# Two expert groups interleaved by halves of a weight unit instead of whole units

### Which function is being tuned?

```python
def hier_moe(h, w_route_group, b_route_group, w_route_expert, b_route_expert,
             w_e_gate, w_e_up, w_e_down):
    ...
    combine = jnp.sum(jax.nn.one_hot(expert_id, N_EXPERTS, dtype=f32) * gate_w[..., None], axis=1)
    y = jnp.zeros((B * S, D), f32)
    for e in range(N_EXPERTS):
        he = jax.nn.silu(t @ w_e_gate[e]) * (t @ w_e_up[e])
        y = y + combine[:, e:e + 1] * (he @ w_e_down[e]).astype(f32)
    return y.reshape(B, S, D).astype(h.dtype)
```

### What does the change do?

The list now holds halves. 24 dense halves stand alone ahead, and 72 dense halves and 96 small ones are then mixed evenly. In the dense group the gate and up of expert 3 come ahead of the down matrix of expert 2; the high and low parts of expert 3's hidden state are made behind the last half of that down matrix. ScalarE and VectorE split one half ahead at each half, and the addition of a dense down half to `x` follows the split at that half. What an engine does per unit stays, behind the second half. The stream's order in the loads follows the list.

```diff
-def _moe_units():
-    large = [(kind, e, q) for kind, e in _stages(0, EPG, False) for q in range(4)]
-    small = [(kind, e, q) for kind, e in _stages(EPG, 2 * EPG, True) for q in range(4)]
-    alone = 11
+def _moe_halves():
+    large = [(kind, e, q, k) for kind, e in _stages(0, EPG, True) for q in range(4) for k in range(2)]
+    small = [(kind, e, q, k) for kind, e in _stages(EPG, 2 * EPG, True) for q in range(4) for k in range(2)]
+    alone = 24
     rest = len(large) - alone
     mixed = sorted([((2 * i + 1) * len(small), 0, v) for i, v in enumerate(large[alone:])] +
                    [((2 * i + 1) * rest, 1, v) for i, v in enumerate(small)])
...
# TensorE
-            def down(u, k, banks):
-
-                for hf_ in range(2):
-                    sub = 2 * u + hf_
-                    pe.wait_ge(s_lo, sub + 1)
-                    if k:
-                        pe.wait_ge(sem("s_me_dn"), 2 * (k - 1) + hf_ + 1)
-                    for b in range(2):
-                        o = banks[:, hf_, b * S:(b + 1) * S]
...
+            def down(sub, k, o):
+
+                pe.wait_ge(s_lo, sub + 1)
+                if k >= 2:
+                    pe.wait_ge(sem("s_me_dn"), k - 1)
+                for b in range(2):
+                    ob = o[:, b * S:(b + 1) * S]
...
# ScalarE (VectorE the same, with low_large)
-            for n, (kind, e, q) in enumerate(MOE):
+            for n, (kind, e, q, k) in enumerate(MOE):
                 j = e // EPG - 1
-                after = MOE[n - 1] if n else None
-                ahead(U_MOE + n)
-                if after == ("U", EPG - 1, 3):
+                split(2 * U_MOE + n + RING)
+                if n and MOE[n - 1] == ("D", EPG - 2, 3, 1):
                     high_large(EPG - 1)
+                if k == 0:
+                    continue
+                after = MOE[n - 2] if n > 1 else None
...
# VectorE
+            def folded_large(n, q, k):
+
+                xs = x[:, 4 * q + 2 * k:4 * q + 2 * k + 2, :].rearrange("p a b -> p (a b)")
+                dve.wait_ge(s_sub, 2 * U_MOE + n + 1)
+                V.tensor_tensor(xs, xs, pm[:, k, :], ALU.add).then_inc(sem("s_me_dn"), 1)
...
-                if kind == "D":
-                    for hf_ in range(2):
-                        xs = x[:, 4 * q + 2 * hf_:4 * q + 2 * hf_ + 2, :].rearrange("p a b -> p (a b)")
-                        dve.wait_ge(s_sub, 2 * u + hf_ + 1)
-                        V.tensor_tensor(xs, xs, pm[:, hf_, :], ALU.add).then_inc(sem("s_me_dn"), 1)
...
+                if kind == "D" and e < DENSE:
+                    folded_large(n, q, k)
```

More of the change, by code:

```diff
@@ L83, in _moe_units @@
                    [((2 * i + 1) * rest, 1, v) for i, v in enumerate(small)])
-    others = [(kind, e, q) for kind, e in _stages(2 * EPG, NEXP, True) for q in range(4)]
+    others = [(kind, e, q, k) for kind, e in _stages(2 * EPG, NEXP, True) for q in range(4) for k in range(2)]
     return large[:alone] + [v for _, _, v in mixed] + others
-MOE = _moe_units()
+MOE = _moe_halves()
 MOE_AT = {v: n for n, v in enumerate(MOE)}
+assert MOE[MOE_AT["D", EPG - 2, 3, 1] + 1][1] >= EPG
 THIRD_AFTER = [("U", 2 * EPG), ("U", 2 * EPG + 1), ("U", 2 * EPG + 2), ("G", 3 * EPG - 1)]
-assert MOE[MOE_AT["U", EPG - 1, 3] + 1][1] >= EPG
 DRAM_AT = {"G": 0, "U": 4, "D": 8}
@@ L304, in program @@
         ST_DV = {}
-        for kind, e, q in MOE:
+        for kind, e, q, half_ in MOE:
             i = e - EPG
-            if 0 <= i < EPG:
+            if half_ and 0 <= i < EPG:
                 told = {("G", 2): [("halves", i - 1)] if i else [], ("G", 3): [("gate", i)], ("U", 3): [("hidden", i)]}.get((kind, q), [])
@@ L387, in _ @@
                 rows = matrix.rearrange("p (t c) -> p t c", t=4 if kind == "D" else KT)
[L388 to L397, removed]
+                if kind == "D" and e < DENSE:
+                    src = rows[:, :, 512 * q + S * k:512 * q + S * (k + 1)]
+                elif kind == "D":
+                    src = rows[:, 2 * k:2 * k + 2, 512 * q:512 * (q + 1)]
+                elif e < DENSE:
+                    src = rows[:, SUB * k:SUB * (k + 1), P * q:P * (q + 1)]
+                else:
+                    src = rows[:, 4 * q + 2 * k:4 * q + 2 * k + 2, :]
+                load(2 * U_MOE + n, src)
             loads(2 * U_AB, N_SUBS)
@@ L812, in _ @@
                 token_rows(b)
-            def column(u, o, first=False):
-                for hf_ in range(2):
[L818 to L821, removed]
-            def down(u, k, banks):
-                for hf_ in range(2):
-                    sub = 2 * u + hf_
-                    pe.wait_ge(s_lo, sub + 1)
-                    if k:
-                        pe.wait_ge(sem("s_me_dn"), 2 * (k - 1) + hf_ + 1)
-                    for b in range(2):
-                        o = banks[:, hf_, b * S:(b + 1) * S]
[L832 to L865, removed]
+            def column(sub, hf_, o, first=False):
+                if first:
+                    pe.wait_ge(sem("s_hlo"), 4 + 2 * hf_ + 2)
+                half(o, sub, 0, 0, h_hi, h_lo, [SUB * hf_ + t for t in range(SUB)],
+                     [hf_ == 0 and t == 0 for t in range(SUB)], [hf_ == 1 and t == SUB - 1 for t in range(SUB)])
@@ new lines, in down @@
+            def down(sub, k, o):
[4 more added lines that the diff above has]
+                    ob = o[:, b * S:(b + 1) * S]
+                    for t in range(4):
+                        w = slice((2 * t + b) * P, (2 * t + b + 1) * P)
+                        T.matmul(ob, w_hi[:, sub % RING, w], hed_hi[:, t, :], start=t == 0, stop=False)
+                        T.matmul(ob, w_hi[:, sub % RING, w], hed_lo[:, t, :], start=False, stop=False)
+                        ins = T.matmul(ob, w_lo[:, sub % RING, w], hed_hi[:, t, :], start=False, stop=t == 3)
+                ins.then_inc(s_sub, 1)
@@ new lines, in packed @@
+            def packed(sub, hf_, out_ap, src_hi, src_lo, k0, first, last):
+                pe.wait_ge(s_lo, sub + 1)
+                for r in range(2):
+                    k = k0 + 2 * hf_ + r
+                    w = slice(4 * r * P, 4 * (r + 1) * P)
+                    T.matmul(out_ap, src_hi[:, k, :], w_hi[:, sub % RING, w], start=k == first, stop=False)
+                    T.matmul(out_ap, src_hi[:, k, :], w_lo[:, sub % RING, w], start=False, stop=False)
+                    ins = T.matmul(out_ap, src_lo[:, k, :], w_hi[:, sub % RING, w], start=False, stop=k == last)
+                ins.then_inc(s_sub, 1)
@@ new lines, in stacked @@
+            def stacked(sub, hf_, out_ap, both, k0, first, last):
+                pe.wait_ge(s_lo, sub + 1)
+                for r in range(2):
+                    k = k0 + 2 * hf_ + r
+                    w = slice(4 * r * P, 4 * (r + 1) * P)
+                    if k == first:
+                        T.matmul(out_ap, both[:, k, :], w_hi[:, sub % RING, w], start=True, stop=False)
+                    ins = T.matmul(out_ap[0:64], both[:, k, 0:64], w_lo[:, sub % RING, w], start=False, stop=False)
+                    if k != first:
+                        ins = T.matmul(out_ap, both[:, k, :], w_hi[:, sub % RING, w], start=False, stop=k == last)
+                ins.then_inc(s_sub, 1)
@@ L945, in turned_small, with large_half @@
                 ins.then_inc(sem("s_me_tr"), 1)
[L947 to L951, removed]
+            def large_half(kind, e, q, k):
+                sub = 2 * U_MOE + MOE_AT[kind, e, q, k]
+                if q == 0 and k == 0:
+                    if kind == "G" and e:
                         pe.wait_ge(sem("s_me_sg"), e)
-                    if kind == "U":
+                    if kind == "U" and e:
                         pe.wait_ge(sem("s_me_up"), e)
[L955 to L958, removed]
+                    if kind == "D":
+                        pe.wait_ge(sem("s_me_he"), e + 1)
+                        if e == 0:
+                            pe.wait_ge(sem("s_gat"), 8)
                 if kind == "G":
-                    column(u, gp[:, q // 2, q % 2 * S:(q % 2 + 1) * S], e == 0 and q == 0)
+                    column(sub, k, gp[:, q // 2, q % 2 * S:(q % 2 + 1) * S], e == 0 and q == 0)
                 elif kind == "U":
-                    column(u, (gp[:, 2, :], pm[:, 4, :])[q // 2][:, q % 2 * S:(q % 2 + 1) * S])
+                    column(sub, k, (gp[:, 2, :], pm[:, 4, :])[q // 2][:, q % 2 * S:(q % 2 + 1) * S])
                 else:
-                    down(u, 4 * e + q, pm[:, 0:2, :])
+                    down(sub, 8 * e + 2 * q + k, pm[:, k, :])
+                if k == 0:
+                    return
                 if (kind, e) == ("G", 0) and q < 2:
@@ L973, in large_unit, with small_half @@
                     gather_two(1)
-            def small_unit(kind, e, q):
-                u, i = U_MOE + MOE_AT[kind, e, q], e - EPG
+            def small_half(kind, e, q, k):
+                sub, i = 2 * U_MOE + MOE_AT[kind, e, q, k], e - EPG
+                first = q == 0 and k == 0
```

(45 more changed lines are left out.)

### What does the profiler show before the change?

The page is one execution under the profiler, slowest core; times in us unless marked ns, Lnnn a source line. Parts: engine busy times, 40 slices in busy tenths (PEclk is TensorE's granted clock), DMA queues, the critical chain, the costliest instruction groups (busy, mean ns, idle before and its releaser), DMA issues.

```text
span 3229.5 us, 57006 instructions
## 1 busy us (share of the span) xinstructions
PE 3004.9 (93%) x22340; PEld 2786.6 (86%) x22340; DVE 2088.2 (65%) x2928; ACT 1536.8 (48%) x2106; POOL 88.1 (3%) x113
## 2 busy tenths in 40 slices
PE   6989999987988988999799999999997899999998
PEld 6978888875977776777699999999997899999998
DVE  5766666665466667888757766776675555555544
ACT  4444444433355555667645544544453444444443
POOL 0000000000000000000000000000001000000000
PEclk9999999997999999999899999999998899999999
DMA  5433333312477877899544444444442455555554
GB/s 194 146 99 117 117 123 119 116 59 58 144 228 249 259 250 250 311 329 340 192 141 144 146 143 142 151 147 144 144 159 80 150 181 177 181 182 179 178 183 137
DMA packets 232518, 548.16 MB, mean 170 GB/s; under 512 B 17280, under 2 KB 99456, under 8 KB 232320
## 3 DMA queue, kind: packets, MB, share of 16 engines
q1 hardware_dynamic: 230240, 539.54, 51.8%
q0 software_dynamic: 1936, 5.64, 0.7%
q10 hardware_dynamic: 144, 0.19, 0.0%
HBM read 540.05 MB, written 2.10 MB: 168 GB/s over the span
## 4 chain that ended last, share of the span: by engine, by line
PE 63%; issue 26%; DVE 8%; ACT 3%; POOL 0%; DVEq 0%; ACTq 0%; POOLq 0%
PE gp L490 17%; PE gp L491 17%; PE gp L492 17%; PE pm L554 3%; DVE arena L2009 2%; PE pm L542 2%; DVE w_lo L1817 1%; ACT w_hi L1255 1%; PE pm L532 1%; DVE arena L1841 1%; DVE h_both L1829 0%; PE pm L1181 0%; POOL arena L418 0%; PE pm L657 0%; PE pm L738 0%
## 5 line engine op out<-in xcount | busy, mean ns | idle before, releaser
L1817 DVE TENSOR_TENSOR w_lo<-stage,w_hi 128x1024 fp32r<-128x1024 f32 x1018 | 1233.3, 1223 | 704.0 <-ACT w_hi L1255 693.5
L1255 ACT ACTIVATE w_hi<-stage 128x1024 fp32r<-128x1024 f32 x1018 | 1064.7, 1055 | 839.0 <-PE gp L492 621.4
L490 PE MATMUL gp<-h_both,w_hi 128*128 128x256 f32 x4432 | 1297.6, 293 | 50.4 <-DVE h_both L1829 23.1
L491 PE MATMUL gp<-h_both,w_hi 128*128 128x256 f32 x4432 | 1258.8, 284 | 0.0
L492 PE MATMUL gp<-h_both,w_lo 128*128 128x256 f32 x4432 | 1258.3, 284 | 0.0
L490 PEld LDWEIGHTS gp<-h_both,w_hi 128*128 128x128 f32 x4432 | 854.9, 193 | 77.1 <-DVE h_both L1829 25.9
L491 PEld LDWEIGHTS gp<-h_both,w_hi 128*128 128x128 f32 x4432 | 855.6, 193 | 2.6 <-issue 1.7
L492 PEld LDWEIGHTS gp<-h_both,w_lo 128*128 128x128 f32 x4432 | 854.5, 193 | 0.0
L490 PE MATMUL gp<-y_both,w_hi 128*128 128x256 f32 x978 | 286.3, 293 | 18.3 <-issue 7.3
L491 PE MATMUL gp<-y_both,w_hi 128*128 128x256 f32 x978 | 280.3, 287 | 0.0
L492 PE MATMUL gp<-y_both,w_lo 128*128 128x256 f32 x978 | 280.2, 286 | 0.0
(11 more groups left out here) (507 smaller groups left out, 3507.1 us busy)
## 6 DMA issues: line engine op xcount, KB each, us to landing
stage<-in_stream SPq DMA_DIRECT2D x1018, 512.0 KB, 4.3
x<-in_x SPq DMA_DIRECT2D x4, 512.0 KB, 6.1
arena<-c POOLq DMA_DIRECT2D x16, 128.0 KB, 2.2
out<-arena SPq DMA_DIRECT2D x4, 512.0 KB, 2.6
arena<-in_lora POOLq DMA_DIRECT2D x8, 192.0 KB, 3.4
arena<-arena POOLq DMA_DIRECT2D x16, 64.0 KB, 2.6
c<-in_c POOLq DMA_DIRECT2D x1, 896.0 KB, 5.0
c<-in_c SPq DMA_DIRECT2D x1, 704.0 KB, 12.9
```

The lines of the kernel that those rows point to most:

```text
L490: T.matmul(o, w_hi[:, slot, w], hi[:, k, :], start=first[t], stop=False)
L491: T.matmul(o, w_hi[:, slot, w], lo[:, k, :], start=False, stop=False)
L1255: A.activation(w_hi[:, slot, :], stage[:, k, :], ACT.Copy).then_inc(s_hi, 1)
L1817: V.tensor_tensor(w_lo[:, slot, :], stage[:, sub % SLOTS, :], w_hi[:, slot, :].bitcast(F32), ALU.subtract).then_inc(s_lo, 1)
```

### What were the times without the change?

| what | value |
|---|---|
| median of three runs | 3226.33 us |
| profiled execution, its own time | 3231.27 us |
| its span | 3229.5 us |
| TensorE busy, share of the span | 93% |
| VectorE, ScalarE busy | 65%, 48% |
| TensorE busy from 1040 to 1120 us (mixed part) | 72.56 of 80 us |
| the same for VectorE, ScalarE | 56.04, 39.85 us |
| DMA in that stretch | 0.82 busy, 252 GB/s |
| TensorE's granted clock in that stretch | 1.00 |
| TensorE waiting for `w_lo`, 890 to 1250 us, all its lines | 9.9 + 7.4 + 2.7 + 2.1 + 0.7 = 22.8 us |

### What did the forecast say?

TensorE was taken to set the pace between about 890 and 1250 us, waiting for the splitting engines. Savings of 11.8 + 9 + 4.6 + 3, about 28 us, less 4 us, gave 3202 us, range 3188 to 3220.

### What happened to the run time?

Run time stayed within half a per cent, down by 0.16%.

Over twenty runs of each kernel the median fell from 3229.03 to 3222.70 us (3219.36 to 3228.02); the ratio of after to before is 0.9984, interval 0.9977 to 0.9991. By the ratio the kernel is faster by about 5 us (by the medians 6), where 24 were forecast. The profiled execution has a span of 3224.2 us (before: 3229.5).

What follows compares the result with a forecast made beforehand.

Steps and rivals of the forecast that it cites:

- TensorE sets the pace in the mixed part: Between about 890 and 1250 us TensorE was claimed to set the pace, its waits for the splitting engines included.
- the places where two small halves stand in a row: In the mixed list of dense and small halves, 24 places claimed to wait about 0.5 us each, 12 us.
- The waits for the low part: TensorE's 22.8 us of waiting for the weights' low part in the mixed part; 9 us claimed as saved.
- The gathered tokens' 4.6 us: TensorE's wait at the small group's start; all 4.6 us claimed to go, with that start one dense matrix column later.
- The last dense hidden state: The last dense expert's down matrix waited 6.1 us for it; about 3 us claimed to remain, 3 us saved.
- The 11.8 us for the addition to `x`: Dense down units waited for a bank held until the first addition to `x`; all 11.8 us claimed as saved.
- The feared other side: ScalarE's and VectorE's queues lag at 72 pairs, 0.6 us each, 43 us against 28 saved: 3241 us; chance of slower 0.06.
- Four microseconds were taken off for long operations on the splitting engines: Where SiLU or a product on ScalarE or VectorE finds less split in advance, 4 us taken off the saving.

### Why was the prediction wrong?

The change was forecast to save 24 us (3202 us) and saved 5 to 6: 3222.70 us against 3229.03. The main cause is a new wait at the borders of the small group's stages, 21.3 us in five waits, which takes back most of the 26.6 us by which the other waits fell. With nothing changed but the place of the pairs of small halves, so that a dense half stands at every border, the kernel took 3199.9 us (ratio to before 0.9898), and those five waits fell to 6.8 us.

- That TensorE sets the pace in the mixed part and that waits there are on the path was right: with the pairs moved, its waits fell further and the part took 428.4 us instead of 449.0. That the change's own waits fell by 5.3 us in all, and the time by about as much, is in part chance: the lower clock cost some 8 us more than before, and smaller gains between the other matmuls made up for most of that.
- The step that failed was the price of the places where two small halves stand in a row: 24 places, all at about 0.5 us, 12 us in the sum. The list has 23, and they cost about 32 us. In the middle of a stage such a place costs 0.62 us. But the list repeats every seven halves and a small stage is exactly two periods, so 11 of the 23 lay on a stage border. Six of these cost 0.6 to 0.7 us as well; at the other five, where the next stage's first matmul needs VectorE's work on the stage just finished, the wait is 3.3 to 4.8 us. The forecast counted the pairs and did not ask where they fall, nor what the second half of a pair depends on besides its weights. In whole units, 37 dense and 48 small, a dense unit of two halves, 5.8 us, stood at nine of the eleven borders, none of the five among the other two, and the trace before showed no wait of this kind.
- The waits for the low part were forecast to fall by 9 us and fell by 8.1 (22.8 to 14.7). The gathered tokens' 4.6 us went entirely, as forecast; no run changed that part alone. The last dense hidden state was forecast to give 3 us and gave 2.1 (6.1 to 4.0).
- The 11.8 us for the addition to `x` went, but they were only in part a cost of their own. With the addition by halves alone, in the order of before, the same matmuls then waited 6.3 us for weights instead of 0.7, and all waits for weights together grew by 3.2 us. That kernel took 3219.58 us (ratio 0.9971, interval 0.9960 to 0.9982): this one part, alone, is worth about as much as the whole change or more (0.9984, 0.9977 to 0.9991). It is also what the order by halves cannot do without: with both additions put behind the second half the kernel took 3253.0 us, and the wait for `x` was 21.8 us.
- The feared other side, splitting engines that are late at each of 72 pairs, did not come: the waits for weights fell.
- Four microseconds were taken off for long operations on the splitting engines. VectorE's queue of splits and such operations is what the five borders wait for, at five times that price.

The five waits also cost TensorE its clock for a while, about 9 us in all by the distances between the starts of its matmuls (an estimate). Behind the one of 4.18 us its 256-column matmuls started 0.21 us apart for some 3 us and then 0.12, and the granted clock from 960 to 1040 us was 0.94, where it was 1.00 before the change. The two paces are the levels of 1.2 and 2.4 GHz. The Trainium skill, "TensorE: Matmul & The Clock Gate", section "What's actually happening", has the lower level as the state that follows idling, and this trace agrees, with the lower pace behind the wait of 4.18 us. Moving the pairs brought the clock from 960 to 1120 us back to 1.00. Of the 20.6 us that this gained in the mixed part, the waits at the borders are 14.5; by the same estimate the clock there gave about 8, and some 2 were lost elsewhere.

VectorE's share is its queue, here in the wait of 4.45 us for the addition that completes a small gate. It ran at 977.65 us, behind a split at 974.24, a low part at 975.38 and a split at 976.51, in the order of the program. The same page of the Trainium skill, section "Architectural detail: the array is 16× 32×32, not 1× 128×128", says that ScalarE and VectorE are "strict FIFO"; the trace agrees, since those rows stand in program order, with the pairs on the borders and with the pairs moved.

### What carries over to other kernels?

When two streams of work are interleaved by a ratio, write the pattern out together with the stage borders of each stream: a pattern whose period divides the stage length puts the same awkward place on every border. For each half ask for all that it waits for, its weights and the results of the half before it in its own stream, and keep something independent, as long as that chain, in between. A wait that ends last can hide another behind it, so price the removal of a wait by what remains, not by its length.

### What did the runs show of the hardware that was not expected?

A standstill of TensorE can cost more than its length: the wait of 4.18 us was followed by 1.55 us lost at the lower clock, more than a third on top, and the five waits of 21.3 us together by about 9. Beside that, traces of kernels that are alike up to the experts reached the first dense column at 799.29, 799.71, 801.83, 802.62 and 803.19 us, so some 4 us of a difference between two single traces lie outside the change; lengths of the mixed part are the better measure.
